# A decoder step on one core: in the down groups of both feed-forward stages VectorE adds two partial sums from PSUM itself

## The chip, the core and the metric

The kernel runs on one core of a Trainium2 chip, as one program. The metric is the device time of one execution in microseconds (us); lower is better. The core's engines work side by side and each goes through its own instructions in order: TensorE (matmuls, PE in the profile; its weight loads are PEld), VectorE (DVE), ScalarE (ACT), GpSimd (POOL) and SyncE (SP), which issues most DMAs. They wait for each other through semaphores. Matmuls write PSUM; SBUF is the working memory.

## The reference

One layer of a decoder trunk over 576 tokens (512 of a prompt, 64 of samples), all in float32: a feed-forward part, token mixing, cross-attention, and a second feed-forward part. The change touches only the two feed-forward parts, `ffn1` and `ffn2`:

```python
def macaron_ffn(x, g_pre, w_gate, w_up, w_down, g_post):
    n = rms_norm(x, g_pre)                                  # 576 x 1024
    f = (jax.nn.silu(n @ w_gate) * (n @ w_up)) @ w_down     # 1024 -> 4096 -> 1024
    return x + 0.5 * rms_norm(f, g_post)
```

## The kernel before

**Seven products.** A feed-forward stage is cut into 8 spans of 512 hidden columns. After a plain start it works through `GROUPS`, 44 groups a stage: for each span gate, down, down, up, gate, up, and at the end two more down groups. The down groups of a span's place compute the output of the span before it. A group is one 2 by 2 block product done with seven block products in place of eight (Winograd's form): P1, P5, P6, P2, P7, P4, P3, each of 12 matmuls. Blocks of weights and of activations are summed and subtracted first, and each is then split into a high part (rounded, written by ScalarE) and a low part (the rest, written by VectorE), because a product is done as high by high, high by low and low by high.

**The accumulator x.** Several partial results share a PSUM slot. In slot x of a group PE builds P1, then adds P6, then P7, then P4 (`product(..., False, ...)` adds). In between, the state after P1 is copied to slot y (`copy_p1`), the state after P6 is read (`p6_done`, then `p6_copied`), and the state after P7 is read (`p7_done`, then `p7_copied`). PE may not add the next product to x before the reader has finished: `p7(n)` waits for `p6_copied` and `p4(n)` waits for `p7_copied`. PE's order in a steady group n is P6(n), P2(n), P7(n), P1(n+1), P4(n), P3(n), P5(n+1). So the reader of the state after P6 has the length of P2, and the reader of the state after P7 has the length of P1(n+1), before PE has to stand still.

**Who reads.** In gate and up groups ScalarE copies both states into `part6` and `part7` in SBUF (L1055 and L1067). In down groups before the change it does the same, 128x576 each. The output rows `f` gather all spans: f_part(n, 0, 0) gets the state after P6, f_part(n, 1, 0) minus the state after P7. For the spans after the first (`adds(n)`) GpSimd adds the two copies to `f` (`add_p6`, L772, and `subtract_p7`, L777). VectorE adds P5, P2's slot, P4's slot and P3's slot to `f` straight from PSUM (`take_p5` L1791, `take_y` L1780, `take_x` L1797, `take_z` L1808). The last down group of a stage differs already: there VectorE does all six (`take_second` L1908, `take_third` L1914).

**The weights' chain.** For each next group: VectorE forms `q13` (`sum_q13`, L1686), GpSimd forms the second sum (L763, `sum_q2`), ScalarE writes its high part (L1009, `high_q2`), VectorE its low part (L1700, `low_q2`), then GpSimd forms the last sum (L768, `sum_q4`). The other pieces are L1005/L1695 (`high_q13`, `low_q13`), L1012/L1705 (`high_a2`, `low_a2`), L1001/L1690 (`high_a11`, `low_a11`) and L1016/L1710 (`high_q4`, `low_q4`). `mo` holds the split hidden activations (`conv_high` L958, `conv_low` L1589), `turned` their sums. "turn" groups are the gate groups that follow an up group.

**What sets the order.** Nothing is scheduled by a tool: each engine's code in `group(n)` is the order. SP only loads slabs of weights, and waits for the sums that free them.

Of the kernel before, what the change touches and what calls it, by code (L numbers as in the profile page):

```python
# [18 lines left out]
P = 128  # L19
# [4 lines left out]
NB = 8  # L24
# [157 lines left out]
def build(nc, a, out):  # L182
# [11 lines left out]
    with ctx:  # L194
# [32 lines left out]
        ro = views("region_o", [("osm", [P, CW], F32), ("gsm", [P, CT, NB * DEC], F32)], [("part7", [P, 2, HALF], F32)])  # L227
# [151 lines left out]
        f12_part, f22_part = (sem(x) for x in ("f12_part", "f22_part"))  # L379
# [212 lines left out]
        def down_count(name, n):  # L592

            return (2 * SPANS - 3) * STAGE[name] + 2 * GROUPS[n][1] + GROUPS[n][2] - 1

# [134 lines left out]
        def _(pool):  # L730
# [26 lines left out]
            def ffn(name):  # L757
# [90 lines left out]
        def _(act):  # L848
# [95 lines left out]
            def ffn(name, post, beside=None):  # L944
# [81 lines left out]
                def part_of(n, part, place):  # L1026
                    return part[:, :, :] if is_kind(n, "down") else part[:, place]

# [14 lines left out]
                def copy_p6(n):  # L1043

                    if adds(n - 1):
                        act.wait_ge(f12_part, down_count(name, n - 1))
                    elif adds(n):
                        wait_use_freed(act, group_use(name, n - 1, "x"))
                    act.wait_ge(p6_done, group_count(name, n))
                    if is_kind(n, "down") and not adds(n):  # L1050
                        wait_f_free()
                        dst = f_part(n, 0, 0)
                    else:
                        dst = part_of(n, part6, n % 2)
                    nc.scalar.activation(dst, x_of(n), ACT.Copy).then_inc(p6_copied, 1)  # L1055

                def copy_p7(n):

                    if adds(n - 1):
                        act.wait_ge(f22_part, down_count(name, n - 1))  # L1060
                    elif adds(n):
# [1761 lines left out]
```

## Time and profile before

| | us |
|---|---|
| median of 3 runs | 1603.81 (1603.4 to 1604.44) |
| the profiled execution, its time | 1602.79 |
| its span in the trace | 1601.0 |
| PE busy | 1560.1 |
| DVE busy | 1279.3 |
| ACT busy | 838.2 |
| POOL busy | 372.9 |

The span is the time from the first to the last instruction in the trace; 1.8 us lie outside it. The matmuls of the two grouped stages (L2443) fill 640.6 + 368.8 = 1009.4 us of it. The granted TensorE clock is 0.997 of full speed over the span, so PE works at its upper level (2.4 GHz) throughout. A row of the timeline gives start, duration, engine, line and operation, the tile written and the tiles read, and in brackets the idle time just before and what ended it. The records of neighbouring instructions of one engine overlap by some 0.07 us.

### The profile page before, as it was taken

To read this page: it belongs to the slowest core of one execution; us is meant where nothing else is said; L and a number is where in the kernel's file an instruction comes from. 1 tells how busy PE (TensorE), PEld (TensorE's weight loads), DVE (VectorE), ACT (ScalarE), POOL (GpSimd) and SP (SyncE) were. 2 spreads that over 40 slices of the span, in tenths; PEclk is the share of its full clock that TensorE was granted. 3 is DMA by queue.
4 is the path that set the end of the run, shared out by engine and by line. 5 is a ranking of instruction groups with operands and counts; after the bars stand their busy time and mean duration, and the time that the engine had idled before them with its cause. 6 is when DMAs were issued, how large, how long until landed. Compare 5 with 4: busy or idle time off the path is not lost.

```text
span 1601.0 us, 28958 instructions
## 1 busy us (share of the span) xinstructions
PE 1560.1 (97%) x11664; PEld 1503.7 (94%) x11664; DVE 1279.3 (80%) x1661; ACT 838.2 (52%) x1524; POOL 372.9 (23%) x287
## 2 busy tenths in 40 slices
PE   8999999999999989999999999999999999999997
PEld 7999999999999989998989869899999999999997
DVE  5879898988988886999354532797989889898986
ACT  6555555555555564642453433555555546465554
POOL 2121433323334220000010110012243342433413
PEclk9999999999999999999999999999999999999999
DMA  5132323232323331223353552113232322233221
GB/s 181 54 106 80 103 83 106 80 106 80 106 83 102 107 114 54 93 93 120 106 177 113 190 179 80 54 53 106 82 104 85 101 89 97 85 100 101 85 80 60
DMA packets 121460, 159.12 MB, mean 99 GB/s; under 512 B 3645, under 2 KB 98449, under 8 KB 121320
## 3 DMA queue, kind: packets, MB, share of 16 engines
q1 hardware_dynamic: 115744, 138.16, 27.2%
q0 software_dynamic: 5488, 19.10, 3.4%
q8 instruction: 93, 1.52, 0.4%
q14 instruction: 39, 0.32, 0.1%
q10 hardware_dynamic: 96, 0.02, 0.0%
HBM read 152.22 MB, written 5.40 MB: 98 GB/s over the span
## 4 chain that ended last, share of the span: by engine, by line
PE 67%; DVE 19%; issue 5%; ACT 5%; POOL 3%; DMA 1%; DVEq 0%; ACTq 0%; POOLq 0%
PE slot L2443 43%; PE slot L2239 15%; DVE f L2026 4%; POOL raw L763 3%; PE slot L2285 3%; DVE q L1686 2%; DVE mo L1589 2%; ACT wu L1012 2%; DVE turned L1593 1%; DVE wu L1690 1%; PE slot L2267 1%; PE slot L2684 1%; PE slot L2705 1%; PE slot L2741 1%; DVE f L1531 1%
## 5 line engine op out<-in xcount | busy, mean ns | idle before, releaser
L2443 PE MATMUL slot<-nb,wu 128*128 128x288 f32 x4704 | 640.6, 296 | 10.5 <-ACT part L1067 7.3
L2443 PEld LDWEIGHTS slot<-nb,wu 128*128 128x128 f32 x4704 | 629.6, 188 | 18.0 <-ACT part L1067 13.9
L2443 PE MATMUL slot<-mo,wu 128*128 128x288 f32 x2688 | 368.8, 295 | 4.4 <-ACT part L1067 2.0
L2443 PEld LDWEIGHTS slot<-mo,wu 128*128 128x128 f32 x2688 | 361.2, 188 | 7.1 <-ACT part L1067 2.5
L763 POOL TENSOR_TENSOR raw<-raw,q 128x512 f32<-128x512 f32 x88 | 119.8, 1361 | 711.4 <-DVE q L1686 537.7
L1695 DVE TENSOR_TENSOR wu<-q,wu 128x1024 fp32r<-128x1024 f32 x86 | 145.1, 1687 | 15.2 <-ACT wu L1005 15.2
L768 POOL TENSOR_TENSOR raw<-raw 128x512 f32<-128x512 f32 x88 | 116.4, 1323 | 126.5 <-DVE wu L1700 126.5
L1009 ACT ACTIVATE wu<-raw 128x512 fp32r<-128x512 f32 x88 | 55.6, 632 | 160.6 <-POOL raw L763 156.8
L1055 ACT ACTIVATE part<-slot 128x288 f32<-128x288 f32 (+1 forms) x82 | 39.9, 487 | 188.4 <-PE slot L2443 188.4
L2239 PE MATMUL slot<-n,wp 128*128 128x288 f32 x960 | 134.8, 298 | 2.4 <-issue 1.9
L2239 PE MATMUL slot<-mid,wp 128*128 128x288 f32 x960 | 133.0, 297 | 4.1 <-DVE mid L1521 2.3
L2239 PEld LDWEIGHTS slot<-mid,wp 128*128 128x128 f32 x960 | 128.6, 189 | 8.1 <-DVE mid L1521 4.2
L2239 PEld LDWEIGHTS slot<-n,wp 128*128 128x128 f32 x960 | 129.0, 189 | 6.0 <-DVE n L1521 3.4
L1705 DVE TENSOR_TENSOR wu<-raw,wu 128x1024 fp32r<-128x1024 f32 x88 | 119.5, 1358 | 17.0 <-ACT wu L1012 15.1
L1012 ACT ACTIVATE wu<-raw 128x1024 fp32r<-128x1024 f32 x88 | 93.4, 1061 | 57.2 <-PE slot L2443 56.9
L1700 DVE TENSOR_TENSOR wu<-raw,wu 128x512 fp32r<-128x512 f32 x88 | 74.7, 849 | 51.4 <-ACT wu L1009 51.4
L1501 DVE TENSOR_TENSOR wp<-raw,wp 128x1024 fp32r<-128x1024 f32 x48 | 58.3, 1217 | 69.7 <-ACT wp L860 69.6
L1686 DVE TENSOR_TENSOR q<-raw 128x1024 f32<-128x1024 f32 x88 | 106.8, 1214 | 0.0
L860 ACT ACTIVATE wp<-raw 128x1024 fp32r<-128x1024 f32 x48 | 50.7, 1058 | 101.3 <-PE slot L2239 85.6
L1005 ACT ACTIVATE wu<-q 128x1024 fp32r<-128x1024 f32 x86 | 90.7, 1055 | 0.0
L2026 DVE SCALAR_TENSOR_TENSOR f<-glu,convw,f 128x512 f32<-128x512 f32 x120 | 81.0, 738 | 0.0
L777 POOL TENSOR_TENSOR f<-f,part 128x576 f32<-128x576 f32 x26 | 63.1, 2427 | 0.0
(309 smaller groups left out, 2052.5 us busy)
## 6 DMA issues: line engine op xcount, KB each, us to landing
raw<-in_ffn_w_gate_dram SPq DMA_DIRECT2D x32, 1024.0 KB, 5.4
raw<-in_ffn_w_up_dram SPq DMA_DIRECT2D x32, 1024.0 KB, 5.4
raw<-in_ffn_w_down_dram SPq DMA_DIRECT2D x64, 512.0 KB, 4.4
raw<-in_mix_w_in_dram SPq DMA_DIRECT2D x8, 1024.0 KB, 5.6
kring<-in_cache_mem_k_dram POOLq DMA_DIRECT2D x6, 1024.0 KB, 5.5
raw<-in_xattn_w_k_dram SPq DMA_DIRECT2D x4, 1024.0 KB, 5.6
raw<-in_xattn_w_v_dram SPq DMA_DIRECT2D x4, 1024.0 KB, 4.9
raw<-in_mix_w_out_dram SPq DMA_DIRECT2D x4, 1024.0 KB, 5.0
```

Of the source, the lines that this page charges most:

```text
L763: nc.gpsimd.tensor_tensor(a11_of(s), a11_of(s), q13[:, 0], ALU.add).then_inc(q2_sum, 1)
L768: nc.gpsimd.tensor_tensor(a11_of(s), a12_of(s), a11_of(s), ALU.add).then_inc(q4_sum, 1)
L777: nc.gpsimd.tensor_tensor(f_part(n, 1, 0), f_part(n, 1, 0), part7[:, :, :], ALU.subtract).then_inc(f22_part, 1)
L1005: nc.scalar.activation(wu[:, P5:P7 + 1:P7 - P5, 0], q13[:, :, :, :], ACT.Copy).then_inc(q13_hi, 1)
L1012: nc.scalar.activation(wu[:, P2:P4 + 1:P4 - P2, 0], a2_of(group_slab(name, n)), ACT.Copy).then_inc(a2_hi, 1)
L1686: V.tensor_tensor(q13[:, :, :, :], a22_and_a11(s), a21_twice(s), ALU.add).then_inc(q13_sum, 1)
L1695: V.tensor_tensor(wu[:, P5:P7 + 1:P7 - P5, 1], q13[:, :, :, :], wu[:, P5:P7 + 1:P7 - P5, 0].bitcast(F32), ALU.subtract).then_inc(q13_lo, 1)
L1700: V.tensor_tensor(wu[:, P6, 1], a11_of(group_slab(name, n)), wu[:, P6, 0].bitcast(F32), ALU.subtract)\
L1705: V.tensor_tensor(wu[:, P2:P4 + 1:P4 - P2, 1], a2_of(group_slab(name, n)), wu[:, P2:P4 + 1:P4 - P2, 0].bitcast(F32), ALU.subtract).then_in ...
L2026: V.scalar_tensor_tensor(out=dst, in0=src, scalar=w, in1=dst, op0=ALU.mult, op1=ALU.add)\
L2239: ins = pe.matmul(slot(u)[:, half, 0:HALF], weights(J)[:, wi, kt], X(xi, kt, half), start=kt == 0 and k == 0, stop=kt == KT - 1 and k == l ...
L2443: ins = pe.matmul(dst[:, q, 0:HALF], wu[:, p, wi, unit], x[:, xi], start=begins, stop=bool(ends), skip_group_check=not (start and 0 in pairs))
```

## The change

In the down groups that add to `f`, `copy_p6`, `copy_p7`, GpSimd's `add_p6` and `subtract_p7`, and their two semaphores go. VectorE does `take_second(n)` right behind `take_p5(n)`, and `take_third(n)` right behind `low_q2(n+1)`; these two now raise `p6_copied` and `p7_copied`. The first two down groups of a stage, which write `f` for the first time, keep ScalarE's copies. `part7` is half as large.

The reordering: ScalarE in turn groups does `copy_p7` ahead of `high_q2` and `silu_c11`. In group 0 `conv_high("756", 1)` stands behind `copy_p6(0)`, where it stood ahead of it, and `conv_high("4", 1)` behind `copy_p7`. VectorE in the first group does `low_q4(0)` ahead of `conv_low("756", 1)`. At the end of a stage (group LAST_UP+1) `low_a11` and `low_q4` move in between the low parts of `mo` ("7", "4", "3").

```diff
@@ GpSimd, ffn
-                def add_p6(n):
-                    pool.wait_ge(p6_copied, group_count(name, n))
-                    nc.gpsimd.tensor_tensor(f_part(n, 0, 0), f_part(n, 0, 0), part6[:, :, :], ALU.add).then_inc(f12_part, 1)
-
-                def subtract_p7(n):
-                    pool.wait_ge(p7_copied, group_count(name, n))
-                    pool.wait_ge(c22_done, group_count(name, n))
-                    nc.gpsimd.tensor_tensor(f_part(n, 1, 0), f_part(n, 1, 0), part7[:, :, :], ALU.subtract).then_inc(f22_part, 1)
...
-                    if adds(n) and n + 1 < NG:
-                        add_p6(n)
                     if n + 1 < NG:
                         sum_q4(n + 1)
-                    if adds(n) and n + 1 < NG:
-                        subtract_p7(n)
@@ ScalarE, first_group and group(n)
                     high_q4(0)
-                    conv_sums_of(1)
...
-                    copy_p6(n)
+                    if not adds(n):
+                        copy_p6(n)
...
                     elif n == 0:
-                        conv_high("4", 1, (s4_sum, pair_count(name, 1)))
-                    if more:
-                        high_q2(n + 1)
+                        conv_high("756", 1, (s6_sum, pair_count(name, 1)))
+
+                    if turn or n == 0:
+                        copy_p7(n)
+                        if n == 0:
+                            conv_high("4", 1, (s4_sum, pair_count(name, 1)))
+                        if more:
+                            high_q2(n + 1)
+                    else:
+                        if more:
+                            act.wait_ge(p6_done, group_count(name, n))
+                            high_q2(n + 1)
+                        if not adds(n):
+                            copy_p7(n)
                     if is_kind(n, "gate"):
                         silu_c11(n)
-                    copy_p7(n)
@@ VectorE, first_group and group(n)
+                    low_q4(0)
                     conv_low("756", 1)
-                    low_q4(0)
...
                     if n == LAST_UP + 1:
-                        for k in ("7", "4", "3"):
-                            conv_low(k, LAST_PAIR)
+                        conv_low("7", LAST_PAIR)
+                        low_a11(n + 1)
+                        conv_low("4", LAST_PAIR)
+                        low_q4(n)
+                        conv_low("3", LAST_PAIR)
...
                     if adds(n):
                         take_p5(n)
+                        take_second(n)
...
-                    if down and not adds(n):
+                    if adds(n):
+                        take_third(n)
+                    elif down:
                         take_p5(n)
...
                 def take_second(n):
 
-                    dve.wait_ge(f12_part, down_count(name, n - 5))
                     dve.wait_ge(p6_done, group_count(name, n))
                     V.tensor_tensor(f_part(n, 0, 0), f_part(n, 0, 0), bank(n, "x"), ALU.add).then_inc(p6_copied, 1)
```

Line numbers of the changed kernel are lower: 1663 is 1686 of before, 1677 is 1700, 1672 is 1695, 1682 is 1705, 1766 is 1791, 1757 is 1780, 1772 is 1797; 1884 and 1890 are `take_second` and `take_third`.

VectorE in the first down group that adds (`f`: output rows, `slot`: PSUM, `q` and `raw`: weights before the split, `wu`: after it). Before:

```order
L1686 TENSOR_TENSOR q<-raw 128x1024 [waits q13_lo,q2_sum,loaded0]
L1791 TENSOR_TENSOR f<-f,slot 128x2x288 [waits p5_done]
L1780 TENSOR_TENSOR f<-slot,f 128x2x288 [waits p2_done]
L1700 TENSOR_TENSOR wu<-raw,wu 128x512 [waits q2_hi]
L1695 TENSOR_TENSOR wu<-q,wu 128x2x512 [waits q13_hi]
```

The same place now:

```order
L1663 TENSOR_TENSOR q<-raw 128x1024 [waits q13_lo,q2_sum,loaded0]
L1766 TENSOR_TENSOR f<-f,slot 128x2x288 [waits p5_done]
L1884 TENSOR_TENSOR f<-f,slot 128x2x288 [waits p6_done]
L1757 TENSOR_TENSOR f<-slot,f 128x2x288 [waits p2_done]
L1677 TENSOR_TENSOR wu<-raw,wu 128x512 [waits q2_hi]
L1890 TENSOR_TENSOR f<-f,slot 128x2x288 [waits p7_done,c22_done]
```

Two sums have come in: L1884 is now third in the group and L1890 sixth; everything behind them on VectorE has moved back by one and by two places.

ScalarE in a gate group that follows an up group (`part`: copy of slot x, `mo`: split activations, `sq`: the gate's silu). Before:

```order
L1009 ACTIVATE wu<-raw 128x512 [waits q2_sum]
L1082 ACTIVATE sq<-slot 128x288 [waits p2_done,slot_free2]
L1067 ACTIVATE part<-slot 128x288 [waits p7_done]
L1005 ACTIVATE wu<-q 128x2x512 [waits q13_sum,p7_done]
```

The same place now:

```order
L1030 ACTIVATE part<-slot 128x288 [waits p6_done]
L940 ACTIVATE mo<-turned 128x3x288 [waits s6_sum,job_done]
L1038 ACTIVATE part<-slot 128x288 [waits p7_done]
L991 ACTIVATE wu<-raw 128x512 [waits q2_sum]
L1053 ACTIVATE sq<-slot 128x288 [waits p2_done,slot_free2]
L987 ACTIVATE wu<-q 128x2x512 [waits q13_sum,p7_done]
```

The copy of the state after P7 (L1067, now L1038) has moved ahead of the high part of the second sum and of the silu.

## Rows read from the trace of the kernel before

**Rows 1.** The page: busy time, share of the span, instructions of each engine.

```profile
PE 1560.1 (97%) x11664; PEld 1503.7 (94%) x11664; DVE 1279.3 (80%) x1661; ACT 838.2 (52%) x1524; POOL 372.9 (23%) x287
```

**Rows 2.** Waits of PE: who waited for whom, us in total, times, longest.

```profile
PE slot L2443 <- ACT part L1067: 9.3, 30, 1.1
```

**Rows 3.** Groups of instructions, shapes apart: busy us, mean ns of one, idle before.

```profile
L772 POOL TENSOR_TENSOR f<-f,part 128x576 f32<-128x576 f32 x26 | 37.3, 1434 | 0.0
L777 POOL TENSOR_TENSOR f<-f,part 128x576 f32<-128x576 f32 x26 | 63.1, 2427 | 0.0
L1791 DVE TENSOR_TENSOR f<-f,slot 128x576 f32<-128x576 f32 x32 | 23.7, 742 | 1.6 <-ACT f L1065 1.6
```

**Rows 4.** Timeline of PE from a gate group into two down groups.

```profile
220.47 1.76 PE L2443 MATMUL slot<-mo,wu 128*128 128x288 f32 x12
222.43 3.46 PE L2443 MATMUL slot<-nb,wu 128*128 128x288 f32 x24 [0.20 <-ACT part L1067]
225.72 16.56 PE L2443 MATMUL slot<-mo,wu 128*128 128x288 f32 x123
```

**Rows 5.** Timeline of ACT, POOL and DVE, up group to first down group.

```profile
213.76 1.23 DVE L1705 TENSOR_TENSOR wu<-raw,wu 128x1024 fp32r<-128x1024 f32 x1 [0.57 <-ACT wu L1012]
...
221.97 0.40 ACT L1067 ACTIVATE part<-slot 128x288 f32<-128x288 f32 x1
222.32 0.68 DVE L1700 TENSOR_TENSOR wu<-raw,wu 128x512 fp32r<-128x512 f32 x1
223.08 1.29 POOL L768 TENSOR_TENSOR raw<-raw 128x512 f32<-128x512 f32 x1 [1.97 <-DVE wu L1700]
223.36 2.09 DVE L1695 TENSOR_TENSOR wu<-q,wu 128x1024 fp32r<-128x1024 f32 x1
...
228.81 1.21 DVE L1686 TENSOR_TENSOR q<-raw 128x1024 f32<-128x1024 f32 x1
229.95 0.74 DVE L1791 TENSOR_TENSOR f<-f,slot 128x576 f32<-128x576 f32 x1
230.72 0.76 DVE L1780 TENSOR_TENSOR f<-slot,f 128x576 f32<-128x576 f32 x1
```

**Rows 6.** Timeline of POOL and DVE, first down group to second.

```profile
232.17 1.24 DVE L1700 TENSOR_TENSOR wu<-raw,wu 128x512 fp32r<-128x512 f32 x1 [0.69 <-ACT wu L1009]
234.01 1.85 DVE L1695 TENSOR_TENSOR wu<-q,wu 128x1024 fp32r<-128x1024 f32 x1 [0.60 <-ACT wu L1005]
234.73 2.43 POOL L777 TENSOR_TENSOR f<-f,part 128x576 f32<-128x576 f32 x1
236.62 1.63 DVE L1705 TENSOR_TENSOR wu<-raw,wu 128x1024 fp32r<-128x1024 f32 x1
241.18 0.74 DVE L1791 TENSOR_TENSOR f<-f,slot 128x576 f32<-128x576 f32 x1
```

**Rows 7.** Timeline of DVE, ACT and PE in the last two down groups of ffn1.

```profile
561.15 3.43 PE L2443 MATMUL slot<-mo,wu 128*128 128x288 f32 x24 [0.53 <-DVE mo L1589]
561.66 1.22 DVE L1686 TENSOR_TENSOR q<-raw 128x1024 f32<-128x1024 f32 x1
562.79 0.75 DVE L1791 TENSOR_TENSOR f<-f,slot 128x576 f32<-128x576 f32 x1
...
565.57 8.28 PE L2443 MATMUL slot<-mo,wu 128*128 128x288 f32 x60 [0.99 <-ACT part L1067]
...
573.41 0.75 DVE L1908 TENSOR_TENSOR f<-f,slot 128x576 f32<-128x576 f32 x1
574.22 5.06 PE L2443 MATMUL slot<-mo,wu 128*128 128x288 f32 x36 [0.37 <-DVE f L1908]
```

**Rows 8.** Timeline of PE in group 0 of ffn1.

```profile
81.67 1.86 PE L2443 MATMUL slot<-nb,wu 128*128 128x288 f32 x12 [1.35 <-ACT part L1055]
...
86.19 3.46 PE L2443 MATMUL slot<-nb,wu 128*128 128x288 f32 x24 [1.05 <-ACT part L1067]
89.49 10.70 PE L2443 MATMUL slot<-mo,wu 128*128 128x288 f32 x79
```

More of the change, by code:

```diff
@@ L1024, in y_of @@
                     return y[:, :, 0:HALF] if is_kind(n, "down") else y[:, 0, 0:HALF]
-                def part_of(n, part, place):
-                    return part[:, :, :] if is_kind(n, "down") else part[:, place]
                 def wait_f_free():
@@ L1043, in copy_p6 @@
                 def copy_p6(n):
[L1045 to L1048, printed above, removed]
                     act.wait_ge(p6_done, group_count(name, n))
-                    if is_kind(n, "down") and not adds(n):
+                    if is_kind(n, "down"):
                         wait_f_free()
@@ L1053, in copy_p6 @@
                     else:
-                        dst = part_of(n, part6, n % 2)
+                        dst = part6[:, n % 2]
                     nc.scalar.activation(dst, x_of(n), ACT.Copy).then_inc(p6_copied, 1)
                 def copy_p7(n):
-                    if adds(n - 1):
-                        act.wait_ge(f22_part, down_count(name, n - 1))
-                    elif adds(n):
-                        act.wait_ge(c22_done, group_count(name, n - 1))
                     act.wait_ge(p7_done, group_count(name, n))
-                    if is_kind(n, "down") and not adds(n):
+                    if is_kind(n, "down"):
                         ins = nc.scalar.activation(f_part(n, 1, 0), x_of(n), ACT.Copy, scale=-1.0)
                     else:
-                        ins = nc.scalar.activation(part_of(n, part7, 0), x_of(n), ACT.Copy)
+                        ins = nc.scalar.activation(part7[:, :], x_of(n), ACT.Copy)
                     ins.then_inc(p7_copied, 1)
@@ L1128, in first_group @@
                     high_q4(0)
-                    conv_sums_of(1)
-                def conv_sums_of(pair):
-                    conv_high("756", pair, (s6_sum, pair_count(name, pair)))
                 def group(n):
                     more, turn = n + 1 < NG, is_kind(n - 1, "up") and n - 1 != LAST_UP
-                    copy_p6(n)
+                    if not adds(n):
+                        copy_p6(n)
                     if n == LAST_UP + 1:
@@ L1197, in last_group @@
                         wait_use_freed(act, group_use(name, first, role))
-                    act.wait_ge(f22_part, down_count(name, first))
                     for i in range(4):
@@ L1787, in take_p5 @@
                         dve.wait_ge(p7_copied, group_count(name, n))
-                    elif GROUPS[n][1] > 1:
-                        dve.wait_ge(f22_part, down_count(name, n - 6) if n < NG - 2 else down_count(name, n - 5))
                     dve.wait_ge(p5_done, group_count(name, n))
@@ L1802, in take_z @@
                     u = group_use(name, n, "z")
-                    if adds(n) and n < NG - 1:
-                        dve.wait_ge(f12_part, down_count(name, n))
-                    else:
-                        dve.wait_ge(p6_copied, group_count(name, n))
+                    dve.wait_ge(p6_copied, group_count(name, n))
                     dve.wait_ge(job_done, group_jobs(name, n))
@@ L1857, in group @@
                         low_q2(n + 1)
-                    if down and not adds(n):
+                    if adds(n):
+                        take_third(n)
+                    elif down:
                         take_p5(n)
-                    elif n and not down:
+                    elif n:
                         take_c22(n)
@@ L1898, in group @@
                             take_c12(n)
-                    if more:
-                        low_q4(n + 1)
+                        if more:
+                            low_q4(n + 1)
                 added = [rows_added(name) - ROW_SUMS[name]]
                 def take_second(n):
-                    dve.wait_ge(f12_part, down_count(name, n - 5))
                     dve.wait_ge(p6_done, group_count(name, n))
```

8 lines of the change are left out of this document (2 added, 6 removed).

## The prediction

> **What bounds the kernel now.** I start with the page's busy times: PE is busy 97% of the span, DVE 80% [rows 1]. So nothing that shortens DVE's or POOL's sum of work can give more than PE's idle time, and the question is which gaps of PE the change closes and which it opens. The waits of PE come next: its largest cause inside the grouped stages is ScalarE's copy of the state after P7, 9.3 us over 30 waits [rows 2].
>
> The timeline of PE shows what one such wait costs. Steady matmuls start every 0.133 us: 123 of them take 16.56 us, (16.56 - 0.30) / 122. In the gate group P1 of the next group starts at 220.47, so P4 could start 12 x 0.133 later, at 222.07, and P5 of the down group 24 later, at 225.27. They start at 222.43 and 225.72 [rows 4]: one stall costs 0.45 us. ScalarE's copy ended at 221.97 + 0.40 = 222.37 [rows 5]. The writer's end plus 0.155 us, less the time at which the product could have started, is therefore the price of a stall (0.06 until PE starts, and 0.10 because the weight load is no longer hidden ahead of the first matmul). I use this rule below. Of the 30 waits 26 are this one, in the 13 steady gate groups of each stage; the other four are those of group 0 and of the last pair.
>
> The third thing to see is DVE's state just ahead of a down group. From the 1.23 us instruction at 213.76, which still waited for ScalarE and through it for PE's P4 of the up group, to the sum at 230.72 none of the 22 rows of DVE has an idle entry [rows 5]: it runs through the whole gate group and arrives late. `take_p5` of the first down group starts at 229.95, although P5 was done at about 227.3. Nobody waits for it before the change.
>
> **The change part by part.**
>
> *Removed from ScalarE and POOL:* 26 pairs of copies, and 26 pairs of sums (37.3 + 63.1 us) [rows 3]. PE's gaps in down groups don't stem from them, so this alone gives PE nothing.
>
> *Added to DVE:* 52 sums of 128x576 with one input in PSUM. The row of the same shape is `take_p5`, 0.742 us mean [rows 3], and L1908 at the end of the stage is literally the added one, 0.75 us [rows 7]. That is 52 x 0.74 = 38.5 us. DVE gets about as much back: while POOL added to `f`, three weight splits of a down group took 1.24, 1.85 and 1.63 us [rows 6], while in the gate and up groups a 512-wide one takes 0.68 and a 1024-wide one 1.23 [rows 5]. That is 0.56 + 0.62 + 0.40 = 1.6 us a group against 1.5 us added. So DVE's busy time will hardly change. But the place counts: the new sum comes ahead of what is relieved.
>
> On that relief, the trace first: L1705 took 1.63 us with POOL's L777 running until 237.16, that is for 0.54 us of it [rows 6], and L1791 with its one input in SBUF took 0.74 us whatever POOL did. The Trainium skill, page "SBUF — State Buffer", section "Who interferes with whom", says that a VectorE instruction with two SBUF inputs is blocked by a GpSimd one that reads SBUF, and one with a single SBUF input is not. By that rule the relief would be the 0.54 us of overlap where the row gives 0.42; I take the row's.
>
> *First down group of a pair, P7.* P7 waits for `p6_copied`. It could start 36 matmuls after 225.72, at 230.52 [rows 4]. Before, ScalarE had copied at once. Now `take_second` comes behind `take_p5`, which ends at 229.95 + 0.74 = 230.69 [rows 5]; successive records overlap by 0.08, so it runs 230.61 to 231.36. With the rule, P7 effectively starts at 231.51, **0.99 us later**. What PE may gain in the gate group ahead changes nothing here, since DVE's chain hangs on P4 of the up group. Behind `take_second` wait `take_y` and the weights' chain; the latter starts at 232.17 for ScalarE's sake anyway [rows 6]. `take_third` comes behind P7's end at about 233.1 and ends at 233.9, and P4 could start at 234.7: no stall, 0.6 us to spare.
>
> *Second down group.* DVE is tied to PE again by L1705 at 236.62, which waits for ScalarE's high part after P4; all shifts by 0.99 with PE. From there L1705 shortens from 1.63 to the 1.21 that the least disturbed 1024-wide row takes (L1686, [rows 5]), so `take_p5` moves from 241.18 to 240.76 relative to PE, `take_second` ends at 242.16, and P7 effectively starts at 242.32. It could have at 225.72 + 120 x 0.133 = 241.72: **0.60 us more**. Six pairs in each stage stand like this: 12 x 1.59 = **+19.1 us**.
>
> *Gate groups.* With `copy_p7` ahead of `high_q2` the copy ends well ahead of P4, and 0.45 us come back. They don't stay: P5 of the next group waits for the low part L1695, which ends at 223.36 + 2.09 = 225.45 because POOL's L768 holds it up [rows 5], and DVE's order there is as before. By the rule P5 can start at 225.61 where it could have at 225.27; 0.11 us are left of 0.45. In the 12 gate groups ahead of a pair this is swallowed by P7; in the other 14 it counts: **-1.5 us**. Bounds: 0 and 14 x 0.45 = 6.3.
>
> *Group 0.* `copy_p6` no longer queues behind the split of `turned`, so the 1.35 us wait goes, and the 1.05 us wait too [rows 8]. If nothing else waited, P5 of group 1 would start 3 us earlier than 89.49. But `high_q2` now stands behind the split "4", which wants a late sum of DVE, and the low part of `q13`, which P5 wants, follows it beside POOL's last sum; I come to about 89.1. **-0.35 us** a stage, bounds 0 and -3.
>
> *Last pair.* In group LAST_UP+1 P7 started at 561.15, held by a split of `mo` [rows 7]. Now it waits for `take_second`, behind `sum_q13` (561.66) and `take_p5` (562.79 to 563.54): its end is 564.21 at the earliest, and P7 effectively starts at 564.36, 3.1 us later. A wait goes in return: P4 began at 565.57 because ScalarE's copy was behind, and can now start two products (3.2 us) after P7, at 567.6 against 565.67, so 1.9 late. The 60 matmuls from there end at 575.6. Before, P7 of the last group would have been free at 573.67 but waited for L1908 until 574.32; now that sum is done in time. The stage ends 1.3 us later, or 1.6 if DVE's first split has to wait for ScalarE; I take 1.4. **+2.8 us** for both stages.
>
> Sum: 19.1 - 1.5 - 0.7 + 2.8 = +19.7 us. The profiled execution (span 1601.0, time 1602.79) would become span 1620.7 and time 1622.5. The median of the runs shown is 1.0 us above the profiled one, so I predict 1623.5 us.
>
> **Rivals.**
>
> *The forecast:* P7 of every adding down group waits for DVE. 0.78.
>
> *DVE is no bound, faster.* If `take_second` ended 0.155 us ahead of P7's free start, no new stall would arise, and the copies moved forward would give their whole 0.45 us in 26 gate groups (11.8) and up to 3 us in each group 0. The mechanism would be that relief from POOL makes room on DVE ahead of the down group. For it: 100 us of POOL's work goes, and relief and addition are equal in size. Against it: in the gate group POOL runs only the two weight sums, which stay, and `take_second` would have to end at 230.37 and ends at 231.36. It decides if DVE's chain there were 1.0 us shorter. Time 1603.8 - 11.8 - 6 = 1586, or 1598 if half of it is given back. 0.07.
>
> The Trainium skill, page "Perfetto Trace Analysis", section "Optimizing Scalar/DVE Operations", says that moving work off a saturated VectorE may make sense, but that moving it to GpSimd might not help as the two share a port. The first half speaks for the forecast and the second for this rival; the equal sums above agree with the second, and the place of the work decides.
>
> *Only the first of a pair stalls.* If DVE catches up in the first down group by more than 0.42 us (its idle entries of 0.69 and 0.60 stand there, but ahead of the tie at 236.62), the 0.60 goes: 12 x 0.60 less, 1616.3. 0.08.
>
> *Lateness grows.* `take_third` sits behind `low_q2`, whose operand comes from POOL and ScalarE. If that is 0.6 us later than I take it, P4 stalls too, in 24 groups, at 0.2 us or more each; or L1705 isn't relieved (12 x 0.42 = 5). 1628 to 1633. 0.07, of which most lies inside the range.
>
> **Numbers.** The bounds around the forecast: gate and group 0 at their best -10 us together, relief missing +5, tail +0.6; all at once is unlikely, so 1616 to 1629 for it alone, and 1614 to 1630 with the neighbours. A change within 0.2% (3.2 us) can't be told from none; only a half realised faster rival would land there. Slower 0.90, same 0.03, faster 0.07.
>
> **What would show it.** In the changed profile the waits of PE should name L1884 (26 waits, about 15 to 20 us idle) and no longer L1067's successor; L1884 should start right behind L1766 without idle time in the first group of a pair; DVE's busy time should stay within 10 us of 1279, POOL's fall by 100. A pair of down groups should be 1.6 us longer. The prediction is wrong if DVE's row ahead of the first down group has idle time, or if the price of a stall behind DVE is not that behind ScalarE.

## The result, and the profile after

| | before | after |
|---|---|---|
| median, us | 1604.12 (1603.4 to 1605.82, 4 runs) | 1627.43 (1625.82 to 1629.12, 4 runs) |
| span of the profiled execution, us | 1601.0 | 1626.1 |
| ratio | | 1.0146, 95% interval 1.0134 to 1.0159 |

The change made the kernel 1.5% slower: 23.3 us in the medians, 25.1 in the two profiled spans. Forecast were 19.7 and a median of 1623.5 us.

Page of the changed kernel, busy times, beside [rows 1]:

```profile
PE 1568.2 (96%) x11664; PEld 1507.2 (93%) x11664; DVE 1272.0 (78%) x1713; ACT 808.5 (50%) x1472; POOL 271.6 (17%) x235
```

VectorE's busy time fell by 7 us although 52 sums came to it, and GpSimd's fell by 101. Neither shows anything of the loss. The waits of PE do, beside [rows 2] (us in total, times, longest):

```profile
PE slot L2419 <- DVE f L1884: 21.5, 26, 3.9
PE slot L2419 <- DVE wu L1672: 6.2, 14, 2.1
```

All 30 waits for ScalarE's copy of the state after P7 are gone. In their place stand 26 for `take_second` (L1884) and 14 for the low part of `q13` (L1672): 12 of about 0.17 us in the gate groups ahead of a pair, and one of 2.1 us in each group 0. What the new sums cost, and what came back on VectorE (shapes apart, columns as in [rows 3]; the two last are L1695 and L1705 of before, 1687 and 1358 ns then):

```profile
L1884 DVE TENSOR_TENSOR f<-f,slot 128x576 f32<-128x576 f32 x28 | 20.9, 747 | 0.0
L1890 DVE TENSOR_TENSOR f<-f,slot 128x576 f32<-128x576 f32 x28 | 21.1, 754 | 16.1 <-PE slot L2419 16.1
L1672 DVE TENSOR_TENSOR wu<-q,wu 128x1024 fp32r<-128x1024 f32 x86 | 130.7, 1519 | 8.9 <-ACT wu L987 8.9
L1682 DVE TENSOR_TENSOR wu<-raw,wu 128x1024 fp32r<-128x1024 f32 x88 | 108.4, 1231 | 22.3 <-ACT wu L994 22.3
```

L1884 never has idle time before it: VectorE is late for it each time. L1890 has 16.1 us, it waits for PE and not PE for it.

The timeline of PE in the place of [rows 4] (the place comes 2.6 us later here: 0.3 us stem from before the first stage, the rest is what the change had cost in this stage up to here):

```profile
223.05 1.76 PE L2419 MATMUL slot<-mo,wu 128*128 128x288 f32 x12
224.65 3.36 PE L2419 MATMUL slot<-nb,wu 128*128 128x288 f32 x24
228.19 5.03 PE L2419 MATMUL slot<-mo,wu 128*128 128x288 f32 x36 [0.17 <-DVE wu L1672]
234.00 11.46 PE L2419 MATMUL slot<-mo,wu 128*128 128x288 f32 x84 [0.79 <-DVE f L1884]
245.81 1.86 PE L2419 MATMUL slot<-mo,wu 128*128 128x288 f32 x12 [0.34 <-DVE f L1884]
```

P4 of the gate group now starts without a gap (224.65 = 223.05 + 12 x 0.133). P5 of the down group starts 0.34 us late, for L1672. Then 36 matmuls and P7 is late, 84 matmuls and the next P7 is late. VectorE at the same place, with GpSimd's last weight sum, beside [rows 5, 6]:

```profile
225.66 1.29 POOL L763 TENSOR_TENSOR raw<-raw 128x512 f32<-128x512 f32 x1 [1.96 <-DVE wu L1677]
225.88 2.16 DVE L1672 TENSOR_TENSOR wu<-q,wu 128x1024 fp32r<-128x1024 f32 x1
...
231.40 1.22 DVE L1663 TENSOR_TENSOR q<-raw 128x1024 f32<-128x1024 f32 x1
232.54 0.74 DVE L1766 TENSOR_TENSOR f<-f,slot 128x576 f32<-128x576 f32 x1
233.20 0.74 DVE L1884 TENSOR_TENSOR f<-f,slot 128x576 f32<-128x576 f32 x1
...
235.97 0.75 DVE L1890 TENSOR_TENSOR f<-f,slot 128x576 f32<-128x576 f32 x1 [0.48 <-PE slot L2419]
...
240.19 1.23 DVE L1682 TENSOR_TENSOR wu<-raw,wu 128x1024 fp32r<-128x1024 f32 x1 [0.34 <-ACT wu L994]
```

L1884 ends at 233.94 and PE goes on at 234.00. L1890 waits 0.48 us for P7.

**Where the 25 us are.** Both traces hold the same 7392 grouped matmuls, so the start of each can be compared with that of the same one before. This gives a ledger (us, after less before; worked out from the two traces, not a view):

```
                                     forecast   ffn1    ffn2
first down group of a pair, each               +1.04   +1.05
second down group of a pair, each              +0.60   +0.61
gate group ahead of a pair, each               -0.06   -0.05
  six pairs                            +9.5     +9.5    +9.7
other gate groups, seven at -0.11/-0.12 -0.8    -0.8    -0.8
group 0 and the one behind it         -0.35    +0.94   +0.93
last three groups                      +1.4    +3.07   +3.01
```

The row "six pairs" is the sum of the three above it, six times. The rest of the span is +0.3 ahead of the first stage and -0.9 between the stages. Pairs and gate groups came as forecast. Group 0 and the end of a stage are 1.3 and 1.65 us worse than forecast, in both stages: 2 x (1.3 + 1.65) = 5.9 us. With the -0.6 outside the stages this is the miss of 5.4 (25.1 less 19.7).

Group 0 and the end of ffn1 in the timeline, beside [rows 8] and [rows 7]:

```profile
89.15 13.08 PE L2419 MATMUL slot<-mo,wu 128*128 128x288 f32 x85 [2.09 <-DVE wu L1672]
...
566.00 4.80 PE L2419 MATMUL slot<-mo,wu 128*128 128x288 f32 x30 [0.43 <-DVE mo L1566]
574.73 17.48 PE L2419 MATMUL slot<-mo,wu 128*128 128x288 f32 x119 [3.94 <-DVE f L1884]
```

P7 of the last pair's first group starts 3.4 us later behind its predecessor than before (a gap of 4.23 from start to start, where it was 0.82), at the upper end of the forecast 3.1 to 3.4. The 119 matmuls behind it take 17.48 us where undisturbed ones would take 118 x 0.133 + 0.30 = 16.0: 1.5 us more. What the clock did in group 0 is in the windows (columns: window, us, busy of PE, PEld, DVE, ACT, POOL with counts, granted TensorE clock, DMA share, GB/s):

```profile
84.00:89.00 5.00, 3.06 (x23) 2.80 (x21) 3.73 (x6) 4.12 (x8) 1.27 (x1) 1.00 0.55 191
89.00:93.00 4.00, 3.85 (x18) 3.88 (x19) 4.00 (x7) 0.93 (x2) 0.00 (x0) 0.59 0.00 0
93.00:97.00 4.00, 4.00 (x32) 4.00 (x32) 1.49 (x3) 1.83 (x4) 1.28 (x1) 0.99 0.89 259
```

Behind the gap of group 0 (2.09 us, ahead of P5 of group 1) PE did 18 matmuls in 4 us where it does 32: the granted clock was 0.59 over the window, from a record of half the full speed, 1.2 GHz, over 3.4 us (89.7 to 93.1). The trace has such records at 574.4, 1100.0 and 1584.7 as well: one in each of the four places that came out dearer. Such stretches lengthen the matmuls, so this part of the loss stands in PE's busy time (1560.1 before, 1568.2 now) and not in its waits.

### The profile page after: what moved, and what is told of

It reads as the page before. It is cut to its first block, busy times and chain, and to the rows that moved or that the text cites. A ratio compares the mean times of both kernels' runs of the same rounds, so it can differ in the third digit from the quotient of the medians.

```text
span 1626.1 us, 28860 instructions
## 1 busy us (share of the span) xinstructions
PE 1568.2 (96%) x11664; PEld 1507.2 (93%) x11664; DVE 1272.0 (78%) x1713; ACT 808.5 (50%) x1472; POOL 271.6 (17%) x235
## 4 chain that ended last, share of the span: by engine, by line
PE 51%; DVE 36%; issue 6%; ACT 5%; DMA 1%; POOL 0%; SPq 0%; DVEq 0%; ACTq 0%; POOLq 0%
PE slot L2419 29%; PE slot L2215 14%; DVE q L1663 4%; DVE f L2002 4%; DVE wu L1672 4%; DVE mo L1566 3%; ACT wu L994 3%; DVE turned L1588 2%; DVE wu L1667 2%; PE slot L2261 2%; DVE wu L1682 2%; DVE turned L1570 1%; DVE wu L1687 1%; DVE wu L1677 1%; DVE f L1884 1%
## 5 line engine op out<-in xcount | busy, mean ns | idle before, releaser
L2419 PE MATMUL slot<-mo,wu 128*128 128x288 f32 x2688 | 380.7, 300 | 28.7 <-DVE f L1884 21.5
L2419 PEld LDWEIGHTS slot<-mo,wu 128*128 128x128 f32 x2688 | 366.9, 191 | 39.0 <-DVE f L1884 27.6
L1672 DVE TENSOR_TENSOR wu<-q,wu 128x1024 fp32r<-128x1024 f32 x86 | 130.7, 1519 | 8.9 <-ACT wu L987 8.9
L1682 DVE TENSOR_TENSOR wu<-raw,wu 128x1024 fp32r<-128x1024 f32 x88 | 108.4, 1231 | 22.3 <-ACT wu L994 22.3
L1030 ACT ACTIVATE part<-slot 128x288 f32<-128x288 f32 x56 | 23.0, 411 | 138.5 <-PE slot L2419 138.4
L1677 DVE TENSOR_TENSOR wu<-raw,wu 128x512 fp32r<-128x512 f32 x88 | 60.6, 688 | 36.3 <-ACT wu L991 36.3
L1687 DVE TENSOR_TENSOR wu<-raw,wu 128x512 fp32r<-128x512 f32 x88 | 60.0, 682 | 1.4 <-ACT wu L998 1.4
```

The costliest lines, as they stand in the source:

```text
L1672: V.tensor_tensor(wu[:, P5:P7 + 1:P7 - P5, 1], q13[:, :, :, :], wu[:, P5:P7 + 1:P7 - P5, 0].bitcast(F32), ALU.subtract).then_inc(q13_lo, 1)
L1677: V.tensor_tensor(wu[:, P6, 1], a11_of(group_slab(name, n)), wu[:, P6, 0].bitcast(F32), ALU.subtract)\
L1682: V.tensor_tensor(wu[:, P2:P4 + 1:P4 - P2, 1], a2_of(group_slab(name, n)), wu[:, P2:P4 + 1:P4 - P2, 0].bitcast(F32), ALU.subtract).then_in ...
L1687: V.tensor_tensor(wu[:, P3, 1], a11_of(group_slab(name, n)), wu[:, P3, 0].bitcast(F32), ALU.subtract)\
L2419: ins = pe.matmul(dst[:, q, 0:HALF], wu[:, p, wi, unit], x[:, xi], start=begins, stop=bool(ends), skip_group_check=not (start and 0 in pairs))
```

## Experiments

Of each kernel the time is its median against runs of the kernel before on the same chip, whose medians lay between 1603.7 and 1603.8 us.

**The reordering alone.** The kernel before, with all moves of the change and none of its sums.

```diff
 # ScalarE, group(n); GpSimd and the copies as before
+                    if turn or n == 0:
+                        copy_p7(n)
...
+                        high_q2(n + 1)
 # VectorE: low_q4(0) ahead of conv_low("756", 1); low_a11 and low_q4 between the low parts of group LAST_UP+1
```

> The reordering alone: sums by ScalarE's copies and GpSimd as in the kernel before, everything else in the changed order. Late VectorE (my theory: the cost comes from where take_second stands): no stall of P7 in down groups, the 26 gate groups give 0.1 us each, group 0 costs about 0.9 us a stage as in the changed kernel; time within 2 us of before, about 1603. Rival (the reordering itself carries the loss): about 1620 or more. Second rival (the copies moved forward should have given their whole 0.45 us): 1592.

Measured: 1603.73 us, ratio 0.9997 (0.9988 to 1.0007). The gate groups gave 0.12 and 0.06 us as in the changed kernel, the down groups 0.0. What it gains there it loses in the last pairs (+1.6 us a stage, each with 3.4 us at 1.2 GHz). Group 0 cost 0.92 us in ffn1, where the clock fell, and gave 0.55 us in ffn2, where it did not; I had expected a cost in both. The loss is not the reordering's, and neither does it bring anything.

**The sums alone.** The changed kernel with the order of before everywhere.

```diff
 # VectorE and ScalarE of the changed kernel in the order of before, but
                     if adds(n):
                         take_p5(n)
+                        take_second(n)
...
+                    if adds(n):
+                        take_third(n)
```

> The sums by VectorE alone, in the order of before. Late VectorE: P7 of the first down group of a pair restarts at the same time after the gate group as in the changed kernel, so about 1.6 us a pair over before, 19 us, plus the last pair's 3 us a stage; no gap of 2 us in group 0; 1626 to 1629. Rival (reordering carries it): near 1604.

Measured: 1629.48 us, ratio 1.0156 (1.014 to 1.0171). Every pair cost 0.99 + 0.60 us over before, with the gate groups at 0.0. The last three groups cost 4.0 us in ffn1 and 2.8 in ffn2, with 6.8 and 3.4 us at 1.2 GHz. 0.99 and 0.60 are the two numbers worked out in the prediction, from the rows of before: the earlier copy in the gate group only moves time between the gate group and P7.

**The same sum one place earlier.**

```diff
                     if adds(n):
-                        take_p5(n)
                         take_second(n)
+                        take_p5(n)
```

> The changed kernel with take_second ahead of take_p5, the same work in the same group. Late VectorE: P7 is released 0.67 us earlier in each adding down group, so the stall of 1.04 falls to about 0.4 and that of 0.60 goes: 12 x 1.27 = 15 us less and 1 to 3 in the last pairs, about 1610. Rival (VectorE simply has too much work, or PSUM reads and writes get in each other's way): within 3 us of the changed kernel's 1627.

Measured: 1610.49 us, ratio 1.0039 (1.0024 to 1.0054). The first down group of a pair costs 0.38 us over before in place of 1.04, the second nothing in place of 0.60. 17 us of the 23 hang on the order of two instructions of the same length. The timeline (PE, then VectorE, then GpSimd):

```profile
226.08 18.21 PE L2419 MATMUL slot<-mo,wu 128*128 128x288 f32 x132 [0.17 <-DVE wu L1672]
...
230.43 0.74 DVE L1884 TENSOR_TENSOR f<-f,slot 128x576 f32<-128x576 f32 x1
230.65 1.29 POOL L758 TENSOR_TENSOR raw<-raw,q 128x512 f32<-128x512 f32 x1 [5.80 <-DVE q L1663]
231.10 0.74 DVE L1766 TENSOR_TENSOR f<-f,slot 128x576 f32<-128x576 f32 x1
```

The row of 132 matmuls lasts 18.21 us, about 0.45 more than 132 undisturbed ones (131 x 0.1333 + 0.30 = 17.8); what is left of the wait of the first P7, 0.28 us, is in it, too short for an entry of its own.

**The same sum one place later.**

```diff
                     if adds(n):
                         take_p5(n)
-                        take_second(n)
                     if down:
                         take_y(n)
+                    if adds(n):
+                        take_second(n)
```

> The changed kernel with take_second one place further back, behind take_y; the work is the same. Late VectorE: every P7 of an adding down group comes 0.67 us later, 1.65 + 1.34 a pair; 12 x 1.34 = 16 us and 1 us a stage at the end over the changed kernel, about 1645. Rival (place doesn't matter): 1627.

Measured: 1653.83 us, ratio 1.0309 (1.0295 to 1.0323), 26 us over the changed kernel; I had expected 16 to 18. Every down group of a pair costs 1.77 us, first and second alike. `take_y` itself waits for P2 (in the second down group it has an idle entry of 0.41 us for it), so `take_second` now begins 0.67 us after P2 has ended whether VectorE is late or not. The mechanism held; I had added the length of `take_y` where its wait decides.

**Ahead of the weights' sum.** `take_second` as the group's first instruction on VectorE.

```diff
                     elif more:
+                        if adds(n):
+                            take_second(n)
                         sum_q13(n + 1)
...
                     if adds(n):
                         take_p5(n)
-                        take_second(n)
```

> The changed kernel with take_second as the group's first instruction on VectorE, ahead of sum_q13. Late VectorE: no stall of P7 is left in the pairs; the next group's weights come 0.7 us later, which has 0.6 us of room ahead of P4; 1602 to 1607. Rival (too much work on VectorE): above 1620. If the weights' chain has no room, the waits of PE name take_third or a low part of the weights and the time is 1608 to 1615.

Measured: 1629.16 us, ratio 1.0156 (1.0141 to 1.0171): as slow as the changed kernel, and 22 to 27 us over what I expected. By the time alone this is the rival of too much work on VectorE, above 1620; the trace shows another cause. No P7 of a pair waits any more, but every down group of a pair costs 1.0 us (+0.99 and +1.00), all of it ahead of P4:

```profile
236.41 0.63 ACT L991 ACTIVATE wu<-raw 128x512 fp32r<-128x512 f32 x1 [3.38 <-POOL raw L758]
...
237.07 0.69 DVE L1677 TENSOR_TENSOR wu<-raw,wu 128x512 fp32r<-128x512 f32 x1 [0.87 <-ACT wu L991]
237.68 0.75 DVE L1891 TENSOR_TENSOR f<-f,slot 128x576 f32<-128x576 f32 x1
...
238.49 9.86 PE L2420 MATMUL slot<-mo,wu 128*128 128x288 f32 x72 [0.73 <-DVE f L1891]
```

`sum_q13` starts 4.1 us after P5, where it was 3.2 in the changed kernel: 0.9 us later, the length of `take_second` and a wait of its own for P6. So do GpSimd's sum, ScalarE's high part and VectorE's low part L1677. `take_third` (L1891) stands behind L1677, which had 0.87 us of waiting for ScalarE, and P4 waits for `take_third`. I had put P4's room at 0.6 us from the end of P7. But with P7 on time it is less: in the kernel with `take_second` ahead of `take_p5`, `take_third` of the second down group ends at 245.21, which by the rule lets P4 start at 245.37, and P4 starts at 245.73. The later chain used up these 0.36 us. The rival of the prediction in which `take_third` is late through GpSimd and ScalarE is what this kernel shows; the kernel with both sums moved, below, then rules out too much work.

**Only the second sum on VectorE.** The state after P6 copied by ScalarE and added by GpSimd as before, `take_third` as in the change.

```diff
-                    if not adds(n):
-                        copy_p6(n)
+                    copy_p6(n)
...
                     if adds(n):
                         take_p5(n)
-                        take_second(n)
 # GpSimd: add_p6(n) again between sum_q2 and sum_q4
```

> The changed kernel with the state after P6 copied by ScalarE and added by GpSimd as before; VectorE does only take_third. Late VectorE: all of the pairs' loss sits in take_second, so no stall of P7 or P4 in the pairs and about the time of the reordering alone, 1602 to 1606. Rival (each of the two sums costs its share): about 1615.

Measured: 1617.3 us, ratio 1.0079 (1.0066 to 1.0093): not my number. The rival's 1615 is nearer, but a fixed share for each sum it is not: in the changed kernel `take_third` had cost nothing. The pairs cost 0.56 + 0.12 us in P4, for `take_third`, and the last three groups of each stage 4 us, with 6.8 us at 1.2 GHz in them. The timeline of the first down group:

```profile
232.47 1.43 POOL L772 TENSOR_TENSOR f<-f,part 128x576 f32<-128x576 f32 x1
...
233.27 1.18 DVE L1693 TENSOR_TENSOR wu<-raw,wu 128x512 fp32r<-128x512 f32 x1 [0.80 <-ACT wu L1002]
234.38 0.74 DVE L1908 TENSOR_TENSOR f<-f,slot 128x576 f32<-128x576 f32 x1
...
235.17 9.86 PE L2437 MATMUL slot<-mo,wu 128*128 128x288 f32 x72 [0.30 <-DVE f L1908]
```

With GpSimd's `add_p6` (L772) back, the low part L1693 takes 1.18 us in place of 0.69, and `take_third` behind it comes too late. So `take_third` has little room where it stands. P7's lateness is not what saves it elsewhere: in the kernel with `take_second` ahead of `take_p5` the second P7 is on time, and nobody waits for `take_third`, as L1677 takes 0.69 us there.

**Both sums ahead of the weights.** `take_second` ahead of `sum_q13` and `take_third` ahead of `low_q2`. The edit is shown against the kernel with `take_second` ahead of the weights' sum.

```diff
+                    if adds(n):
+                        take_third(n)
                     if more:
                         low_q2(n + 1)
-                    if adds(n):
-                        take_third(n)
```

> take_second ahead of sum_q13 and take_third ahead of low_q2. Run before this with take_second alone moved, 1.0 us a down group came back as a wait of P4 for take_third, which stood behind the late weights (1629). If the lateness of these two sums is all, both waits go and the pairs cost nothing: about 1604 to 1606, the rest being group 0 (-0.6 or, with a stretch at the lower clock, +0.9 a stage) and the last pair (+1.4 a stage). If the weights' chain, later by 0.7 us, is the next bound, PE waits for low parts of weights (L1672 or L1677) in the down groups and the time is 1608 or more.

Measured: 1604.71 us, ratio 1.0002 (0.9993 to 1.0011). All down groups of the pairs stand at 0.0 against before. The same 52 sums on VectorE cost nothing where PE doesn't wait for them; its busy time is even 24 us above that of the changed kernel (1296.3), because GpSimd's last sum again meets L1672 in the down groups (155.1 us of L1672 in place of 130.7). Busy time says nothing here. The last three groups still cost 0.65 us in ffn1 and 1.4 in ffn2, the latter with 3.4 us at 1.2 GHz.

**The same, with group 0 and the last pair as before.**

```diff
 # on top of the kernel above: group 0 (both engines) and group LAST_UP+1 (VectorE) in the order of before
```

> As e8_both_early, with group 0 and the last pair in the order of before. The gate groups give 1.15 us a stage, group 0 nothing, the last pair about 0: 1601 to 1602, that is 0.1% below before. If group 0 or the last pair need the new order to gain, it is at or above e8.

Measured: 1603.03 us, ratio 0.9992 (0.9983 to 1.0001): not to be told from before, 0.8 us below it in the medians. Group 0 stands at 0.0, the last three groups at +0.3.

**The clock in group 0.** The changed kernel with group 0 alone in the order of before.

```diff
 # ScalarE, group 0 and the end of first_group
-                        conv_high("756", 1, (s6_sum, pair_count(name, 1)))
+                        conv_high("4", 1, (s4_sum, pair_count(name, 1)))
 # with conv_high("756", 1) back at the end of first_group, high_q2 and silu_c11 ahead of copy_p7,
 # and on VectorE conv_low("756", 1) ahead of low_q4(0)
```

> The changed kernel with group 0 of both stages in the order of before (two gaps of PE of 1.35 and 1.05 us in place of one of 2.1). Theory: the new order is worth -0.6 us a stage when the lower clock does not set in there and costs +0.9 when it does, which it did in most of the profiles with the one long gap and in none with the two. So group 0 shows 0.0 against before in both stages, no row at 1.2 GHz there, and the time is 0 to 2 us below the changed kernel's. Rival (the clock falls there for another reason): a stretch at the lower clock in group 0 here too.

Measured: 1629.17 us, ratio 1.016 (1.0146 to 1.0174). Half of it came true: group 0 is at 0.0 in both stages and the clock is full there, but the time didn't fall; the interval overlaps that of the changed kernel. The profiled execution was the slowest of the four (1632.0), and its ledger shows other changes beside group 0. The last three groups of ffn1 cost 4.3 us over before in place of 3.07, with 6.8 us at 1.2 GHz (from 575.0) in place of 3.4. Ahead of the first stage 2.1 us more passed, between the stages 1.0 more, and behind the last stage 1.4 more, there with 10.2 us at 1.2 GHz (at 1609) in place of 6.8. So these runs don't show that the fall in group 0 costs time in the median. The sharper comparison is inside one execution, in the kernel with `take_second` first. Its two stages run the same group 0 with the same gap of 2.1 us:

```profile
89.00:93.00 4.00, 3.18 (x24) 3.21 (x25) 4.00 (x7) 1.73 (x4) 0.00 (x0) 1.00 0.01 2
...
1089.00:1093.00 4.00, 3.92 (x18) 3.95 (x19) 4.00 (x6) 0.87 (x2) 0.00 (x0) 0.59 0.02 4
```

In ffn1 the clock stayed full and group 0 came 0.58 us earlier than before; in ffn2 it fell to 1.2 GHz over 3.4 us and group 0 came 0.94 us later. The fall cost 1.5 us, and the reordering without it gives 0.6. I had forecast 0.35. Over the seven kernels profiled with that gap (the changed one, and the experiments that keep its group 0) the fall stands there in 9 of 14 stages, and in none of the 8 stages of the four kernels (before among them) whose group 0 has the old order, with its two shorter gaps.

The same execution prices the fall in the last pair too. Both stages have the same gap there; ffn1 keeps the full clock and ffn2 has a record at 1.2 GHz from 1567.6 for 3.4 us:

```profile
565.59 16.26 PE L2419 MATMUL slot<-mo,wu 128*128 128x288 f32 x120 [3.26 <-DVE f L1884]
...
1566.33 17.77 PE L2419 MATMUL slot<-mo,wu 128*128 128x288 f32 x120 [3.27 <-DVE f L1884]
```

The same 120 matmuls take 1.5 us longer, and the last three groups cost 1.0 us over before in ffn1 and 2.55 in ffn2. Why the clock falls in one stage and not in the other is open.

**Closing the gap of group 0.** The kernel with both sums early and the old last pair, with group 0 in the new order but ScalarE's split "4" behind `high_q13` and `copy_p1`.

```diff
                     if turn or n == 0:
                         copy_p7(n)
-                        if n == 0:
-                            conv_high("4", 1, (s4_sum, pair_count(name, 1)))
                         if more:
                             high_q2(n + 1)
...
+                    if n == 0:
+                        conv_high("4", 1, (s4_sum, pair_count(name, 1)))
                     if turn:
                         conv_late(n - 1)
```

> As e9_early_old_ends, but group 0 in the new order with ScalarE's split 4 moved behind high_q13 and copy_p1, so that low_q13 of group 1 isn't late. The gap of 2.1 us ahead of P5 of group 1 shrinks to about 0.2: 2.5 us less a stage than e9, 1598. If the gap stays, something else than the split 4 held high_q2, and the time is that of e8 or e9.

Measured: 1597.98 us, ratio 0.996 (0.9948 to 0.9973). Group 0 is 2.7 us earlier than before in both stages: P5 of group 1 starts without a gap. The kernel with both sums early, which has the split "4" ahead of `high_q2`, still has the 2.1 us, so it is that split that makes them. No record at 1.2 GHz stands there. One does stand in the last pair of ffn1 (559.9), behind a gap of 1.84 us, and none behind the same gap in ffn2.

**Freeing the low part of q13 in the gate groups.** In turn groups ScalarE does `high_q13` ahead of `high_q2`, VectorE `take_c22` and `low_q13` ahead of `low_q2`.

```diff
                     if turn:
                         copy_p7(n)
                         act.wait_ge(p7_done, group_count(name, n))
+                        high_q13(n + 1)
                         high_q2(n + 1)
...
+                    if turn:
+                        take_c22(n)
+                        low_q13(n + 1)
                     if more:
                         low_q2(n + 1)
```

> As e10, and in the gate groups behind an up group high_q13 and low_q13 stand ahead of high_q2 and low_q2, so GpSimd's last sum no longer holds low_q13 up. Theory: P5 waited for low_q13 there and ate 0.34 of the 0.45 us that the earlier copy gave; now all of it comes: 26 x 0.34 = 8.8 us below e10, about 1590. Rival (the held up time goes to another wait of P5 or P7): near e10.

Measured: 1590.14 us, ratio 0.9909 (0.9896 to 0.9923). The gate groups give 0.45 to 0.47 us each, where they gave 0.05 to 0.12, and the time is 7.8 us below the kernel above it (expected 8.8). The timeline:

```profile
218.53 1.21 DVE L1678 TENSOR_TENSOR wu<-q,wu 128x1024 fp32r<-128x1024 f32 x1
...
219.66 0.68 DVE L1683 TENSOR_TENSOR wu<-raw,wu 128x512 fp32r<-128x512 f32 x1
...
220.42 1.44 POOL L763 TENSOR_TENSOR raw<-raw 128x512 f32<-128x512 f32 x1 [3.47 <-DVE wu L1683]
220.63 1.55 DVE L1572 TENSOR_TENSOR mo<-turned,mo 128x288 fp32r<-128x288 f32 x1
220.96 17.85 PE L2429 MATMUL slot<-mo,wu 128*128 128x288 f32 x132
```

The low part of `q13` takes 1.21 us in place of 2.1. GpSimd's sum now meets a split of `mo` (1.55 us in place of 0.45), for which nobody waits. P5 starts without an entry, at 220.96.

**The same order with the sums of before.** ScalarE's copies and GpSimd's sums in the order of the kernel above.

```diff
 # the kernel before, with the reordered gate groups and group 0 of the kernel above, its own last pair,
 # and copy_p6, copy_p7, add_p6, subtract_p7 as they were
```

> The order of e11 with the sums done as in the kernel before, by ScalarE's copies and GpSimd. It tells what the sums by VectorE are worth where nothing waits for them: theory, nothing, since PE is the bound and both fit beside it, so within 2 us of e11. Rival: GpSimd's sums block splits of VectorE (1.24, 1.85 and 1.63 us where 0.68 and 1.21 would do) and this one is slower by more than 2 us.

Measured: 1591.06 us, ratio 0.9922 (0.9908 to 0.9936); the two intervals overlap. In the medians the sums by VectorE are worth 0.9 us, which these runs can't tell from nothing. In the two profiled executions the grouped stages differ by more, 1.5 and 1.2 us, of which 1.1 a stage stand in the pairs: the two down groups of a pair together stand at +0.29 (ffn1) and +0.23 us (ffn2) on average here, where GpSimd's sums hold up the splits of weights (1.18 us for the 512-wide one in place of 0.68), and at +0.10 and +0.05 with VectorE's sums. So the rival of more than 2 us isn't ruled out. What is shown is that nearly all of the 13 us below before come from the order, with either way of doing the sums.

## Why the prediction was right, and where it was off

The forecast was 1623.5 us, the median 1627.43. The signs named ahead came: 26 waits of PE for L1884, no idle time before L1884, VectorE's busy time within 10 us, GpSimd's 101 us less, a pair 1.6 us longer. The idle time of those waits is 21.5 us where 15 to 20 were named; the two of the last pairs hold 3.9 us each.

- **What bounds the kernel.** PE, by the waits at the accumulator x. Right: the loss of 25 us shows in PE's waits and, for some 6 us of it at the lower clock, in PE's own busy time, and not in VectorE's or GpSimd's.
- **VectorE's total hardly changes.** Right (1279.3 to 1272.0), and the kernel with both sums early shows that it decides nothing here: 24 us more of it, 23 us faster.
- **The price of a stall**, the writer's end plus 0.155 us less the free start. Right behind VectorE too: 233.94 against a free start of 228.19 + 0.10 + 36 x 0.133 = 233.09 gives 1.01, measured 1.04.
- **First and second down group,** 0.99 and 0.60 us. Measured 0.99 and 0.60 against before with the gate group's share left in. The anchors were right: VectorE's chain hung on P4 of the up group in the one and on ScalarE's high part in the other, and L1705 did fall, from 1.63 to 1.23. So the rival in which only the first of a pair stalls is out: the second cost its 0.60 us in all 12 pairs.
- **`take_third` without a stall.** Right for the changed kernel. But the room stated for it, 0.6 us, holds only while P7 is late; with P7 on time it is some 0.36 us. It stalled P4 when the weights' chain ahead of it came 0.9 us later (1.0 us a group), and when `add_p6` was back and held up L1693 (0.56 + 0.12 a pair). The rival "lateness grows" named this mechanism; I had given it too little weight as soon as something else moves.
- **Gate groups,** 0.11 of 0.45 us left, through L1672. Measured 0.11 to 0.12, and the cause shown by moving L1672: all 0.45 came back.

The Trainium skill, page "SBUF — State Buffer", section "Who interferes with whom", says that a VectorE instruction with two SBUF inputs contends with a GpSimd instruction that reads SBUF, that the shared ports are an exclusive lock, and that the order of issue decides who blocks. By that rule L1672, which starts second, should end one undisturbed length after GpSimd's sum. The trace agrees within 0.12 us: in the changed kernel GpSimd's sum ran from 225.66 to 226.95, and L1672 ended at 228.04, 1.09 after it, where its undisturbed length is 1.21 us (its row in the kernel with the gate groups reordered).

- **Group 0 and the last pair**, -0.35 and +1.4 a stage, are the terms that were mis-sized: measured +0.94 and +3.0, both outside the bounds that I had given (0 to -3, and 0.6 over for the tail). Their mechanism was right where the clock stayed full (-0.58 in group 0; at the end a P7 3.4 us later, and the 3.0 less 1.5 for the clock leaves 1.5, where 1.4 was forecast). What I left out is the clock: behind the 2.1 us gap of group 0 PE was granted 1.2 GHz for 3.4 us, which cost 1.5 us. So the clock had not been full throughout before the change, as I had written from its mean: nothing of this stood inside the grouped stages, but two such records did stand behind them (583.7 and 1583.8), where PE had just idled for up to 1.6 and 2.7 us at a time; the page's clock digits, all 9, hid them, and I had read no more than those. In the last pair the price is the same 1.5 us: 119 matmuls took 17.5 us in place of 16.0, and in the kernel with `take_second` first the two stages differ there by 1.5. That the total stayed inside the range all the same owes something to luck: the pairs, three quarters of the loss, came out exact, and these two terms were wrong by 5.9 us together.
- **The faster rival** needed VectorE 1.0 us earlier ahead of the down group. No kernel here got that by relief from GpSimd; only a change of order took `take_second` early enough.

## What to carry to other kernels

Moving a read of an accumulator to another engine changes who releases the next product, and what counts is what stands ahead of the read in that engine's queue, not how much work the engine has: the same 52 sums cost 7, 23, 25 or 50 us or nothing, by one or two places. Before moving such a read, lay the engine's rows beside the free start of the product that waits for it, and look what stands ahead of the second read once the first is on time. When a stall that is removed gives back less than its length, look for what waits next at the same place; here it was a weight split that GpSimd's sum held up, and moving it gave 8 us.

## What the runs showed of the hardware

- A gap of PE of about 2.1 us inside a dense stage was followed in 9 of 14 cases by 3.4 us at a granted clock of 1.2 GHz (18 matmuls in 4 us where 32 go), at a price of 1.5 us. Two gaps of 1.35 to 1.5 and 1.05 us with 3 us of matmuls between were not followed by one in 8 cases. In the last pair it followed a gap of 3.3 to 4.6 us in 9 of 10 stages, of 2.1 to 2.2 us in 3 of 6, and of 1.84 us in 1 of 6.
- VectorE's adds of a PSUM tile to an SBUF tile, 128x576, took 0.74 to 0.76 us in every run, with GpSimd at work or not; with both inputs in SBUF a 1024-wide split took 1.21 us alone and 2.1 to 2.2 beside a GpSimd sum that had begun 0.2 us before it.
